# Attention values turned on VectorE and stored token-major, with later inversion beats and head-wise query loads

## The chip, the cores and the metric

The kernel runs on all 8 cores of one Trainium2 chip. Each core writes 256 of the 2,048 tokens of the output: two tiles of 128 rows. What spans all tokens (keys, values, the delta rule's state) each core works out for itself, so the cores don't exchange data in the stretches told of here. The metric is the device time in microseconds of the slowest core.

## The reference, cut to what matters

One decoder layer. The input, normalised, goes through one projection into three mixers A (gated delta rule), B (differential attention) and C (short convolution); each is gated, projected, merged and projected again. The change touches the values `v` of branch B, and the place of work for branch A.

```
proj = einsum('bld,dn->bln', rms_norm(x), w_in)
# A: per chunk of 64 tokens and head
lower = strict_tril((k*beta) @ k.T * decay)
sol = triangular_solve(I + lower, [v*beta, k*beta*exp(g)])   # blocks inverted
# B: per head, two maps m
s = q[m] @ k[m].T - slope * distance                          # causal
p = softmax(s[0]) - lam * softmax(s[1])
o = p @ v                                                     # v: tokens x 128
```

## The kernel before, in words

A float32 product is made of three matmuls of rounded parts (high x high, low x high, high x low: lines 1038 to 1040). A weight, once loaded, is split by ACT into its high part and by POOL (or VectorE) into its low part, both in `w_r`. Activations lie as features x tokens, `xT_hi` and `xT_lo`.

The program runs in stages: the delta rule's keys and values for all tokens (to about 225 us); then 32 **beats** (225 to 425 us), one for each block of 128 features x 512 tokens, K of four heads in beats 0 to 15 and V of four heads in beats 16 to 31; then "own" blocks of the core's 256 tokens and the loop over 16 chunks of the delta rule (425 to 648 us); attention, eight items j (head h = j // 2, tile t = j % 2), to 790 us; and the merge.

**A beat.** TensorE makes the block (24 x 3 matmuls of 128x512; one weight of a head serves four beats). VectorE takes the bank, scaled by the row norm (`tt` at line 1839): a K block into `raw`, a V block into `stage`. ACT stores it: a V block as one DMA of 128x512 into `v_saved` (features x tokens; line 1543). In beats 2 to 17 there also runs the **gram** of one chunk: TensorE turns `kT` (L1131), multiplies (L1044) into a bank, and VectorE multiplies that bank by `dec`, which frees it for the next gram; SP stores the result in `low_all` (L717).

**The inversions.** VectorE inverts the chunks' unit-triangular blocks in two batches of eight: batch 0 in six pieces, one a beat from beat `INV_FROM[0]` = 14, batch 1 in seven pieces from beat 21. A batch starts with a clearing of `inv_Tt` (L2005) and reads `inv_L`, which SP loads from `low_all` in pieces of 128 B (L726): for batch 0 as grams are stored, for batch 1 at once, when inverse 0 is done. After a batch ACT makes `inv_prod` (`invert_turn`), and SP stores `inv_Tt` and `inv_prod` into `diag` (L731, L734); batch 1 clears `inv_Tt` only when both stores of batch 0 have landed, and `xo_lo`, the low part of the core's own tokens (L2058), is made by VectorE only when those of batch 1 have. The own blocks on TensorE read `xo_hi` and `xo_lo`.

**What sets the order.** Each engine runs its program in order, as written by hand; waits are on semaphores. SP's queue issues all loads in one row: weights (`load_wide` L620, `load_own` L672), gram and inversion loads, keys, queries and values. The weights of a V head are requested by SP in the row in which the inversions' DMAs stand; those of block 24 stand behind the `inv_L` loads of batch 1. V blocks wait for their `stage` column by `block_free`, which counts the store four beats earlier.

**Attention.** For a head, K (64 partitions x 2 maps x 2,048, two DMAs of 1 MB, high and low) goes to one of two buffers `k_in` (`load_keys`, L694), the queries to `q_in` (`load_queries`, L689: head 0, and then the heads 1 to 3 at once), V to `v_in` (`load_values`, L698). TensorE turns V's 16 blocks of a head (`turn_values`, L1302), ACT copies them into `v_rows`; scores (L1290) go to VectorE and POOL (`biased`, `combine`), the probabilities are turned (`turn_probs`, L1313), and `weigh` (L1328) multiplies them with `v_rows`. Own blocks, two an item, fill the gaps. At a change of head a sum of squares is taken (L1336).

## Time and profile before

| | us |
|---|---|
| median of 3 runs (860.24 to 862.23) | 862.15 |
| profiled execution, device time | 857.95 |
| its span, slowest core (core 3) | 856.1 |
| the cores' spans | 843.9 to 856.1 |
| TensorE busy | 806.2 (94%) |
| VectorE, ACT, POOL busy | 469.0, 345.1, 367.1 |
| mean granted clock of the cores | 0.984 to 0.990 |

All rows below are of core 3, with times from the span's start. TensorE is the engine that is nearly always busy, so the list of its waits says where time is lost; the timelines of the other engines say why. A row `a <- b` of a wait names what came last. Idle time of the other engines costs nothing by itself.

### The profile page before, as it was taken

Reading aid. Unit: us, or ns where it says so; the run is one execution under the profiler, and the core shown is the slowest. Engines: PE = TensorE matmul, PEld = TensorE weight load, DVE = VectorE, ACT = ScalarE, POOL = GpSimd, SP = SyncE. Lnnn points to the kernel's source line nnn. Section 1 sums busy time; section 2 is a strip of 40 time slices with the busy share of each in tenths; the row PEclk is TensorE's granted clock in tenths of the full one; section 3 lists DMA queues with packets and bytes.
Section 4 is the critical chain, followed back from the end, with each engine's and each line's share of the span. In section 5 each row is a group of like instructions: output and inputs, shape, how many; then the busy total and the mean of one; then the engine's idle time right before and its main releaser. Section 6 shows DMA issues by size and latency. Waiting matters only on the chain.

```text
span 856.1 us, 13462 instructions; the slowest of 8 cores (843.9 to 856.1 us)
## 1 busy us (share of the span) xinstructions
PE 806.2 (94%) x5077; PEld 703.9 (82%) x5077; DVE 469.0 (55%) x910; ACT 345.1 (40%) x671; POOL 367.1 (43%) x221
## 2 busy tenths in 40 slices
PE   4999999999998896999989999999999699999997
PEld 3677888888886785888889999999989588989885
DVE  4883948655421226919573235455534545564994
ACT  5771212111463653410223342542234536556662
POOL 2772101111342444212347656666755646545520
PEclk9999999999999898999999999999999889999999
DMA  7521222123787988471596669965889747835881
GB/s 193 179 99 50 111 87 74 73 74 100 139 236 173 240 244 213 134 197 50 153 243 194 189 182 231 258 189 162 233 174 267 187 151 213 201 108 179 276 276 50
DMA packets 114192, 145.17 MB, mean 170 GB/s; under 512 B 32272, under 2 KB 80592, under 8 KB 110800
## 3 DMA queue, kind: packets, MB, share of 16 engines
q1 hardware_dynamic: 105984, 123.31, 52.8%
q10 hardware_dynamic: 8144, 21.01, 7.9%
q8 instruction: 41, 0.67, 0.3%
q14 instruction: 23, 0.19, 0.1%
HBM read 107.55 MB, written 36.73 MB: 169 GB/s over the span
## 4 chain that ended last, share of the span: by engine, by line
PE 76%; DMA 13%; DVE 4%; ACT 3%; issue 2%; SPq 1%; POOL 1%; DVEq 0%; ACTq 0%
PE bank L1038 18%; PE bank L1039 18%; PE bank L1040 18%; PE bank L1044 9%; DMA low_all<-dec 6%; PE bank L1290 2%; DMA k_in<-k_parts 2%; PE bank L1328 2%; PE bank L1078 2%; DVE s_buf L1842 1%; DMA w_slot<-w_own 1%; DMA ktok_all<-ktok_a 1%; PE bank L1265 1%; PE bank L1241 1%; PE bank L1313 1%
## 5 line engine op out<-in xcount | busy, mean ns | idle before, releaser
L918 POOL TENSOR_TENSOR w_r<-w_slot,w_r 128x1024 fp32r<-128x1024 f32 x68 | 172.0, 2530 | 219.6 <-ACT w_r L1431 217.1
L1038 PE MATMUL bank<-xT_hi,w_r 128*128 128x512 f32 x512 | 205.7, 402 | 11.1 <-DVE xT_lo L1842 9.0
L1040 PE MATMUL bank<-xT_hi,w_r 128*128 128x512 f32 x512 | 201.1, 393 | 0.0
L1039 PE MATMUL bank<-xT_lo,w_r 128*128 128x512 f32 x512 | 201.1, 393 | 0.0
L1431 ACT ACTIVATE w_r<-w_slot 128x1024 fp32r<-128x1024 f32 (+1 forms) x74 | 74.7, 1029 | 156.4 <-DMA w_slot<-w_full 76.2
L1038 PE MATMUL bank<-xo_hi,w_r 128*128 128x256 f32 (+1 forms) x448 | 131.9, 294 | 1.2 <-POOL w_r L918 0.8
L1039 PE MATMUL bank<-xo_lo,w_r 128*128 128x256 f32 (+1 forms) x448 | 127.1, 284 | 0.0
L1040 PE MATMUL bank<-xo_hi,w_r 128*128 128x256 f32 (+1 forms) x448 | 126.8, 283 | 0.0
L1038 PEld LDWEIGHTS bank<-xT_hi,w_r 128*128 128x128 f32 x512 | 97.5, 190 | 34.1 <-DVE xT_lo L1842 10.7
L1039 PEld LDWEIGHTS bank<-xT_lo,w_r 128*128 128x128 f32 x512 | 97.5, 190 | 20.5 <-issue 1.0
L1040 PEld LDWEIGHTS bank<-xT_hi,w_r 128*128 128x128 f32 x512 | 97.1, 190 | 20.7
L1038 PEld LDWEIGHTS bank<-xo_hi,w_r 128*128 128x128 f32 x448 | 85.3, 190 | 3.6 <-POOL w_r L918 1.3
L1039 PEld LDWEIGHTS bank<-xo_lo,w_r 128*128 128x128 f32 x448 | 85.1, 190 | 0.9 <-issue 0.5
L1040 PEld LDWEIGHTS bank<-xo_hi,w_r 128*128 128x128 f32 x448 | 85.2, 190 | 0.0
L1842 DVE SCALAR_TENSOR_TENSOR stage<-raw,vec,stage 128x2048 f32<-128x2048 f32 x24 | 66.6, 2777 | 0.9
L918 POOL TENSOR_TENSOR raw<-raw,stage 128x512 fp32r<-128x512 f32 x16 | 21.0, 1313 | 79.3 <-ACT stage L1431 79.3
L918 POOL TENSOR_TENSOR pairM<-low,consts 128x512 f32<-128x512 f32 x16 | 21.0, 1312 | 65.3 <-DMA ktok<-ktok_all 65.3
L1839 DVE TENSOR_TENSOR state<-state_d,bank 128x512 f32<-128x512 f32 x14 | 9.6, 688 | 64.6 <-PE bank L1044 64.6
L2213 DVE CUSTOM_DVE_ANT_0 s_buf<-bank,alibi 128x512 f32<-128x512 f32 x48 | 31.1, 686 | 23.0 <-PE bank L1290 22.9
L1839 DVE TENSOR_TENSOR raw<-bank,rs_pre 128x512 f32<-128x512 f32 x36 | 23.9, 685 | 34.0 <-PE bank L1040 29.9
L1842 DVE SCALAR_TENSOR_TENSOR xT_lo<-stage,vec,xT_hi 128x512 fp32r<-128x512 f32 x32 | 39.2, 1276 | 3.6 <-ACT xT_hi L1431 3.6
L1431 ACT ACTIVATE v_new<-bank 128x512 f32<-128x512 f32 x15 | 9.0, 597 | 79.2 <-PE bank L1044 79.2
(229 smaller groups left out, 1443.3 us busy)
## 6 DMA issues: line engine op xcount, KB each, us to landing
w_slot<-w_own SPq DMA_DIRECT2D x56, 512.0 KB, 5.6
kv_saved<-stage ACTq DMA_DIRECT2D x8, 1024.0 KB, 4.1
k_in<-k_parts SPq DMA_DIRECT2D x8, 1024.0 KB, 11.2
w_slot<-w_full SPq DMA_DIRECT2D x14, 512.0 KB, 4.5
stage<-x_pieces SPq DMA_DIRECT2D x6, 1024.0 KB, 5.8
wb_raw<-w_branch SPq DMA_DIRECT2D x24, 256.0 KB, 4.8
kT<-kv_saved SPq DMA_DIRECT2D x16, 256.0 KB, 6.8
dec<-cum_rows SPq DMA_DIRECT2D x16, 256.0 KB, 5.6
```

The costliest lines, as they stand in the source:

```text
L918: return pool.tensor_tensor(out_, a, b, op)
L1038: pe.matmul(dst, lhs[0], rhs[0], start=first, stop=False)
L1039: pe.matmul(dst, lhs[0], rhs[1], start=False, stop=False)
L1040: return pe.matmul(dst, lhs[1], rhs[0], start=False, stop=last)
L1044: last = pe.matmul(dst[:, h * P:(h + 1) * P], lhs[:, h, :], rhs[:, h, :], start=True, stop=True)
L1078: last = pe.matmul(bank[AB_BANK + rb][0:4 * H, :], w_ab[:, k, :], x[:, k, rb * R:(rb + 1) * R], start=start, stop=stop)
L1290: last = pe.matmul(bank[n % SCORE_BANKS][:, 0:w], q_in[:, h, m, part, t * P:(t + 1) * P].bitcast(F32R), k_in[h % 2][:, m, g * R:g * R + w] ...
L1328: last = pe.matmul(head_bank(h)[:, at:at + P], v_rows[:, b, :], probsT[j % 2][:, b, :], start=(b == 0), stop=(b == item_blocks(j) - 1))
L1431: return act.activation(out_, in_, func, **kw)
L1839: return dve.tensor_tensor(out_, a, b, op)
L1842: return dve.scalar_tensor_tensor(out_, a, s, b, op0, op1)
L2213: dve.tensor_tensor_reduce(s_buf[p][:, m, g * R:g * R + w], bank[n % SCORE_BANKS][:, 0:w], alibi[t][:, g * R:g * R + w], 1.0, -3e38, ALU.a ...
```

## The change

Five things are edited at once.

- **V blocks.** VectorE takes the bank into a scratch tile `v_turn_in`, waits for that, and transposes it, 32x32 block by block, into `stage` (one instruction of 128x512 more in each of 16 beats). ACT no longer stores in the block's beat but in the next one (`store_values(n - 1)`), with four DMAs of 32x16x32, so that `v_saved` lies as tokens x features.
- **Attention's values.** `turn_values` on TensorE (64 transposes) and `take_values` on ACT (16 copies) go; SP loads `v_rows`, now two buffers, straight from `v_saved` in rows of 512 B. The load for the next head is issued in the second item of a head.
- **Inversion beats.** They start at beats 15 and 23 instead of 14 and 21.
- **Keys and queries.** The two halves of K of head 1 are issued two and one own blocks earlier and apart; the queries of a head are loaded by themselves, 0.5 MB a head, and those of heads 2 and 3 just ahead of the K of that head.
- **Chunk 0** of the delta rule is loaded ahead of own weight 4 rather than behind it.

The core of the diff (counts of semaphores left out):

```diff
 BEATS = [(u, rb) for u in range(BEAT_UNIT, len(FULL)) for rb in range(RB)]
+V_BEATS = [n for n, (u, _) in enumerate(BEATS) if FULL[u][0] == "V"]
+STORES = {"K": 16 * 2, "V": 16 * SUBS}
 DECS = 4
 BATCH = 8
 GRAM_FROM = 2
-INV_FROM, INV_BEATS = (14, 21), (6, 7)
+INV_FROM, INV_BEATS = (15, 23), (6, 7)
 BLOCK_CHUNKS = (BATCH + 2, BATCH + 3, BATCH + 3, BATCH + 4)
...
         V_AT = room.at
-        v_in = room("v_in", [P, SEQ])
+        v_rows = [room("v_rows0", [P, TILES, P])]
         K1_AT = room.at
         k_in1 = room("k_in1", [P, MAPS, SEQ])
         assert room.at <= EARLY_END
         VR_AT = room.at
-        v_rows = room("v_rows", [P, TILES, P])
+        v_rows.append(room("v_rows1", [P, TILES, P]))
         S_AT = room.at
...
         k_parts = dram("k_parts", (2, H, P, SEQ))
-        v_saved = dram("v_saved", (H, P, SEQ))
+        v_saved = dram("v_saved", (H, SEQ, P))
         cum_rows = dram("cum_rows", (TILES, H, P))
...
             def load_values(h):
-                sp.dma_start(v_in[:, :], v_saved[h]).then_inc(A["v_ld"], 16)
+                need(sp, A["pv"], OWN_TILES * (h - 1))
+                sp.dma_start(v_rows[h % 2][:, :, :], v_saved[h].rearrange("(t p) f -> p t f", p=P)).then_inc(v_ld[h % 2][0], 16)
...
+            load_chunk(0)
             load_own(4)
-            load_chunk(0)
             for o in range(1, 4):
...
                         load_values(0)
+                    if c == TILES and o == CHUNK_OWNS[c][3]:
+                        load_keys(1, [0])
                 if c + 2 < TILES:
...
                     sp.wait_ge(own_evac, OWNS.index(("sb", H - 1, COL_SC + (H - 1) * P)) + 1)
-                    load_queries(1, H, A["q_rest_ld"])
+                    load_queries(1, 2, A["q_rest_ld"])
...
                         load_gates(d)
-                for o in att_owns(j):
+                h, t = j // OWN_TILES, j % OWN_TILES
+                for n, o in enumerate(att_owns(j)):
                     store_own(o - 1)
                     load_own(o + 4)
-                if j == -1:
-                    load_keys(1)
-                h, t = j // OWN_TILES, j % OWN_TILES
-                if t == 0 and 0 <= h < H - 1:
-                    sp.wait_ge(A["turned"], turns_to_values(h))
-                    load_values(h + 1)
+                    if n == 0 and j == -1:
+                        load_keys(1, [1])
+                    if n == 0 and t == 1 and 0 <= h < H - 1:
+                        if h == 0:
+                            delta_over(sp)
+                        load_values(h + 1)
                 if t == 1 and 0 <= h < H - 2:
                     sp.wait_ge(A["score"], scores_before(j + 1))
+                    load_queries(h + 2, h + 3, A["q_rest_ld"])
                     load_keys(h + 2)
...
                     pe.wait_ge(k_ld[h % 2], 32 * (h // 2 + 1))
-                    if h == 1:
-                        pe.wait_ge(A["q_rest_ld"], 32)
+                    if h:
+                        pe.wait_ge(A["q_rest_ld"], 32 * h)
                 for g in groups:
...
-            def turn_values(h, groups):
-                pe.wait_ge(A["v_ld"], 16 * (h + 1))
-                for g in groups:
-                    dst = turn_bank()
-                    for k in range(R // P):
-                        at = (g * (R // P) + k) * P
-                        last = pe.transpose(dst[:, k * P:(k + 1) * P], v_in[:, at:at + P], ident)
-                    last.then_inc(A["turn"], 1)
             def turn_probs(j, groups):
...
                     if t == 0:
+                        pe.wait_ge(v_ld[h % 2][0], v_ld[h % 2][1] + 16 * (h // 2 + 1))
                         need(pe, A["on"], h - 1)
                         if h:
                             pe.wait_ge(own_evac, TWO_BANK_OWNS)
                 at = t * P
                 blocks = [b for b in blocks if b < item_blocks(j)]
                 for b in blocks:
-                    last = pe.matmul(head_bank(h)[:, at:at + P], v_rows[:, b, :], probsT[j % 2][:, b, :],
+                    last = pe.matmul(head_bank(h)[:, at:at + P], v_rows[h % 2][:, b, :], probsT[j % 2][:, b, :],
                                      start=(b == 0), stop=(b == item_blocks(j) - 1))
...
                     turn_probs(j, late)
-                if t == 0 and 0 < h < H:
-                    own_part(owns[1], range(KT // 2))
-                    turn_values(h, early)
-                    own_part(owns[1], range(KT // 2, KT))
-                    turn_values(h, late)
-                else:
-                    for o in owns[1:]:
-                        own_block(o)
+                for o in owns[1:]:
+                    own_block(o)
                 if t == 0 and h:
...
                     act.wait_ge(*block_stored(n - RB))
-                if kind == "K":
-                    block_free(act, n)
-                    f(stage[0][:, cols].bitcast(F32R), raw[0][:, GDN_CONV - 1:][:, cols], ACT.Copy).then_inc(staged, 1)
-                    act.wait_ge(staged, len(CONVS) + n + 1)
-                    act.dma_start(k_parts[0, h, :, cols], stage[0][:, cols]).then_inc(store_by[n % RB][0], 16)
-                else:
-                    act.dma_start(v_saved[h, :, cols], stage[0][:, cols]).then_inc(store_by[n % RB][0], 16)
+                block_free(act, n)
+                f(stage[0][:, cols].bitcast(F32R), raw[0][:, GDN_CONV - 1:][:, cols], ACT.Copy).then_inc(staged, 1)
+                act.wait_ge(staged, len(CONVS) + n + 1)
+                act.dma_start(k_parts[0, h, :, cols], stage[0][:, cols]).then_inc(store_by[n % RB][0], 16)
+            def store_values(n):
+                u, rb = BEATS[n]
+                cols = slice(rb * R, (rb + 1) * R)
+                act.wait_ge(*block_stored(n - RB))
+                act.wait_ge(v_turned, vec_over + V_BEATS.index(n) + 1)
+                for s in range(SUBS):
+                    rows = slice(s * SUB, (s + 1) * SUB)
+                    act.dma_start(v_saved[FULL[u][1], cols, rows].rearrange("(b r) f -> r b f", r=SUB),
+                                  stage[0][rows, cols].rearrange("r (b f) -> r b f", f=SUB)).then_inc(store_by[n % RB][0], 16)
...
                     own_high(1)
-                beat_block(n)
+                if FULL[u][0] == "K":
+                    beat_block(n)
                 if 0 <= n - 1 < K_BEATS:
                     beat_low(n - 1)
+                if n - 1 >= K_BEATS:
+                    store_values(n - 1)
                 if n == K_BEATS + 2:
...
                     block_free(dve, BEATS.index((u, rb)))
-                    dst = stage[slot(u)][:, cols]
+                    need(dve, v_turned, vec_over + V_BEATS.index(BEATS.index((u, rb))))
+                    dst = v_turn_in[:, :]
                 else:
...
                 tt(dst, src[:, :], rs_block(rb), ALU.mult).then_inc(evac, 1)
+                if kind == "V":
+                    dve.wait_ge(evac, n + 1)
+                    dve.transpose(stage[0][:, cols], v_turn_in[:, :]).then_inc(v_turned, 1)
```

Where instructions move, the engine's own order shows it. First VectorE at the start of the first inversion, before (`dec` is the gram, `raw<-bank` a take):

```order
L1839 TENSOR_TENSOR dec_107<-bank,dec_107 128x512 [waits c_dec,c_gram]
L1839 TENSOR_TENSOR raw_92<-bank,rs_pre 128x512 [waits x_ld0,rs_ready,block_mm]
L2005 MEMSET inv_Tt 128x1024 [waits conv_done,stored1]
L2007 MEMSET inv_Tt 128x32 [waits c_inv_step]
L1839 TENSOR_TENSOR inv_prod<-inv_Tt,inv_L 128x31 [waits c_inv_step,c_inv_ld]
```

and now:

```order
L1827 TENSOR_TENSOR dec_108<-bank,dec_108 128x512 [waits c_dec,c_gram]
L1827 TENSOR_TENSOR raw_92<-bank,rs_pre 128x512 [waits x_ld0,rs_ready,block_mm]
L1830 SCALAR_TENSOR_TENSOR log_coef<-tab_lnss,tab_cumlnb 128x4 [waits c_ln]
L1830 SCALAR_TENSOR_TENSOR log_coef<-tab_lnss,tab_lnb 128x4
L1827 TENSOR_TENSOR dec_109<-bank,dec_109 128x512 [waits c_dec,c_gram]
L1827 TENSOR_TENSOR raw_92<-bank,rs_last 128x512 [waits x_ld1,rs_ready,block_mm]
L1997 MEMSET inv_Tt 128x1024 [waits conv_done,stored1]
L1999 MEMSET inv_Tt 128x32 [waits c_inv_step]
L1827 TENSOR_TENSOR inv_prod<-inv_Tt,inv_L 128x31 [waits c_inv_step,c_inv_ld]
```

One more gram and one more take now stand ahead of the clearing and of the first product, which waits for `inv_L`.

Second, ACT between the inversions, before (`w_r_87<-w_slot_75` is the high part of block 24's weights, and `inv_prod<-inv_Tt` is `invert_turn(0)`):

```order
L1543 DMA v_saved<-stage_96 128x512 [waits x_ld1,evac]
L1431 ACTIVATE inv_prod<-inv_Tt 128x1024 [waits c_inv_done]
L1543 DMA v_saved<-stage_96 128x512 [waits stored0,evac]
L1431 ACTIVATE w_r_87<-w_slot_75 128x1024 [waits block_mm,wf_ld0]
L1543 DMA v_saved<-stage_96 128x512 [waits stored1,evac]
```

and now:

```order
L1537 DMA v_saved<-stage_96 32x16x32 [waits vec_ld,x_ld1]
L1537 DMA v_saved<-stage_96 32x16x32 x3
L1418 ACTIVATE w_r_87<-w_slot_75 128x1024 [waits block_mm,wf_ld0]
L1418 ACTIVATE inv_prod<-inv_Tt 128x1024 [waits c_inv_done]
L1537 DMA v_saved<-stage_96 32x16x32 [waits vec_ld,stored0]
L1537 DMA v_saved<-stage_96 32x16x32 x3
```

The turn stands behind the weights' high part, and each V store is four DMAs, one beat later.

Third, SP at the start of attention, before (`k_in_177` is K of head 1, `gates` the stores of own blocks):

```order
L672 DMA w_slot_75<-w_own 128x1024 [waits own_mm]
L684 DMA gates<-gate_st_116 128x256 [waits own_evac]
L672 DMA w_slot_76<-w_own 128x1024 [waits own_mm]
L684 DMA gates<-gate_st_117 128x256 [waits own_evac]
L672 DMA w_slot_79<-w_own 128x1024 [waits own_mm]
L694 DMA k_in_177<-k_parts 64x2x2048 x2
L684 DMA gates<-gate_st_118 128x256 [waits own_evac]
L672 DMA w_slot_80<-w_own 128x1024 [waits own_mm]
L698 DMA v_in<-v_saved 128x2048 [waits a_turned]
```

and now (it is `k_in_178`):

```order
L672 DMA w_slot_80<-w_own 128x1024 [waits own_mm]
L684 DMA gates<-gate_st_116 128x256 [waits own_evac]
L672 DMA w_slot_75<-w_own 128x1024 [waits own_mm]
L694 DMA k_in_178<-k_parts 64x2x2048
L684 DMA gates<-gate_st_117 128x256 [waits own_evac]
L672 DMA w_slot_76<-w_own 128x1024 [waits own_mm]
L694 DMA k_in_178<-k_parts 64x2x2048
L684 DMA gates<-gate_st_118 128x256 [waits own_evac]
L672 DMA w_slot_79<-w_own 128x1024 [waits own_mm]
```

The halves of K are two and one own weights earlier, and the load of the values of head 1 no longer stands here.

## Rows read from the trace of the kernel before

**Rows 1.** Waits of TensorE: engine, line, waited for: us, times, longest

```profile
PE bank L1044 <- DVE dec L1839: 8.5, 2, 8.3
PE bank L1290 <- DMA k_in<-k_parts: 7.2, 1, 7.2
```

**Rows 2.** VectorE, 312 to 336 us: start, us, operation [idle before, releaser]

```profile
327.37 0.21 DVE L1839 TENSOR_TENSOR inv_prod<-inv_Tt,inv_L 128x31 f32<-128x31 f32 x1 [8.51 <-DMA inv_L<-low_all]
...
331.69 0.67 DVE L1839 TENSOR_TENSOR dec<-bank,dec 128x512 f32<-128x512 f32 x1
```

**Rows 3.** Windows: us, busy PE PEld DVE ACT POOL, PEclk, DMA share, GB/s

```profile
332.40:336.00 3.60, 3.58 (x13) 3.25 (x14) 3.60 (x15) 1.30 (x4) 2.22 (x1) 0.53 0.83 137
...
685.70:690.80 5.10, 5.06 (x20) 4.71 (x21) 3.65 (x6) 0.00 (x0) 0.92 (x1) 0.50 0.48 193
...
385.00:395.00 10.00, 10.00 (x46) 8.28 (x45) 10.00 (x45) 0.00 (x0) 0.00 (x0) 1.00 0.14 53
```

**Rows 4.** SP's queue, 340 to 416 us, as a timeline

```profile
367.52 1.27 SPq L620 DMA_DIRECT2D w_slot<-w_full  x1
...
370.91 1.14 SPq L734 DMA_DIRECT2D diag<-inv_prod  x1
...
415.60 0.52 SPq L734 DMA_DIRECT2D diag<-inv_prod  x1
```

**Rows 5.** ACT, 360 to 390 us, as a timeline

```profile
364.05 2.13 ACT L1431 ACTIVATE inv_prod<-inv_Tt 128x1024 f32<-128x1024 f32 x1 [6.04 <-DVEq L2033]
...
374.68 1.06 ACT L1431 ACTIVATE w_r<-w_slot 128x1024 fp32r<-128x1024 f32 x1 [8.51 <-DMA w_slot<-w_full]
```

**Rows 6.** POOL, 374 to 383 us, as a timeline

```profile
375.82 2.40 POOL L918 TENSOR_TENSOR w_r<-w_slot,w_r 128x1024 fp32r<-128x1024 f32 x1 [21.03 <-ACT w_r L1431]
```

**Rows 7.** VectorE, 360 to 452 us, as a timeline

```profile
370.63 0.69 DVE L1839 TENSOR_TENSOR stage<-bank,rs_pre 128x512 f32<-128x512 f32 x1 [4.75 <-PE bank L1040]
382.24 0.91 DVE L2005 MEMSET inv_Tt<- 128x1024 f32 x1 [10.92 <-DMA diag<-inv_prod]
...
422.50 1.33 DVE L2058 CAST xo_lo<-xT_lo 128x1056 fp32r<-128x1056 f32 x2 [2.22 <-DMA diag<-inv_prod]
```

**Rows 8.** TensorE, first matmul of the own blocks, as a timeline

```profile
424.83 0.28 PE L1038 MATMUL bank<-xo_hi,w_r 128*128 128x264 f32 x1
```

**Rows 9.** The page's DMA issues: count, KB each, us to landing

```profile
w_slot<-w_full SPq DMA_DIRECT2D x14, 512.0 KB, 4.5
```

**Rows 10.** VectorE by shape: operation, count | busy us, mean ns | idle before

```profile
L1842 DVE SCALAR_TENSOR_TENSOR xT_lo<-stage,vec,xT_hi 128x512 fp32r<-128x512 f32 x32 | 39.2, 1276 | 3.6 <-ACT xT_hi L1431 3.6
...
L1839 DVE TENSOR_TENSOR stage<-bank,rs_pre 128x512 f32<-128x512 f32 x12 | 8.2, 690 | 14.2 <-PE bank L1040 13.9 <-DVE inv_Tt L1839 0.2
```

**Rows 11.** DMA in 363.9 to 368 us: packets, MB, share of 16 engines

```profile
q1 hardware_dynamic: 2336, 0.30, 45.7%
```

**Rows 12.** The chain that ended last: time, us, what

```profile
665.36 0.87 PE bank L1302 x8
670.11 15.54 DMA k_in<-k_parts
```

**Rows 13.** SP's queue, 640 to 745 us, as a timeline

```profile
660.46 0.33 SPq L672 DMA_DIRECT2D w_slot<-w_own  x1
...
664.24 0.33 SPq L672 DMA_DIRECT2D w_slot<-w_own  x1
...
669.49 1.22 SPq L694 DMA_DIRECT2D k_in<-k_parts  x2
...
700.30 1.22 SPq L694 DMA_DIRECT2D k_in<-k_parts  x2
```

**Rows 14.** VectorE, 684 to 692 us, as a timeline

```profile
688.62 2.34 DVE L1842 SCALAR_TENSOR_TENSOR s_buf<-s_buf,att_small 128x2048 f32<-128x2048 f32 x1
```

**Rows 15.** The K loads issued in 695 to 720 us

```profile
DMA to landing us min/median/max: 9.5/11.7/13.9
```

**Rows 16.** TensorE at the first change of head, as a timeline

```profile
715.80 0.70 PE L1336 MATMUL bank<-sq_b,consts 128*128 128x256 f32 x2 [0.31 <-ACT v_rows L1431]
```

More of the change, by code:

```diff
@@ L182, in item_groups @@
     return -(-item_blocks(j) * P // R)
-def turns_to_values(h):
-    return (h + 1) * RB + sum(item_groups(j) for j in range(h * OWN_TILES + 1 if h else 0)) + max(0, h - 1)
 def turns_to_probs(j):
-    return max(1, (j + 1) // OWN_TILES) * RB + sum(item_groups(i) for i in range(j + 1)) + max(0, (j - 1) // OWN_TILES)
+    return sum(item_groups(i) for i in range(j + 1)) + max(0, (j - 1) // OWN_TILES)
 def scores_before(j):
@@ L289, in rs_block @@
             return rs_last[:, :] if rb == RB - 1 else rs_pre[:, rb * R:(rb + 1) * R]
+        v_turn_in = nc.alloc_sbuf_tensor_at("v_turn_in", [P, R], F32, offset=GATE_AT)
         def own_columns(block, slot):
@@ L463, in build @@
         vec_ld, small_ld = sem("vec_ld"), sem("small_ld")
+        v_turned, vec_over = vec_ld, 16
         x_ld = sems("x_ld", 2)
@@ L479, in build @@
         qa_done, qa_st = sem("qa_done"), sems("qa_st", 2)
-        x_ld_over = [64 + sum(32 if FULL[u][0] == "K" else 16 for u, _ in BEATS[n::RB]) for n in (2, 3)]
+        x_ld_over = [64 + sum(STORES[FULL[u][0]] for u, _ in BEATS[n::RB]) for n in (2, 3)]
         gate_out = [(s, 0) for s in sems("gate_out", 2)] + list(zip(x_ld, x_ld_over)) + [(small_ld, 80)]
@@ L504, in build @@
                                         "turned", "pv", "sq", "rs", "on", "y",
[L505 to L506 removed]
+                                        "alibi", "alibi_ld", "q_ld", "q_rest_ld")}
+        k_ld, v_ld = sems("k_ld", 2), [(sem("v_ld"), 0), (cum_stored, 16)]
         M = {n: sem("m_" + n) for n in ("wo_hi", "wo_lo", "y_hi", "y_lo", "wb_hi", "wb_lo", "wb_lo_dve", "mm",
@@ L527, in block_stored @@
         def block_stored(n):
-            pairs = [32 if FULL[BEATS[m][0]][0] == "K" else 16 for m in range(n % RB, n + 1, RB)]
+            pairs = [STORES[FULL[BEATS[m][0]][0]] for m in range(n % RB, n + 1, RB)]
             return store_by[n % RB][0], store_by[n % RB][1] + sum(pairs)
@@ L844, in load_wb @@
                     sp.wait_ge(A["score"], scores_before(OWN_TILES * (H - 1)))
-                    sp.wait_ge(A["turned"], turns_to_values(H - 1))
+                    sp.wait_ge(A["pv"], OWN_TILES * (H - 1))
                 elif n < WB_SLOTS:
@@ L1349, in _ @@
             pe.wait_ge(Q["rs"], 2 * OWN_TILES)
-            turn_values(0, early)
             for o in owns[1:]:
                 own_block(o)
-            turn_values(0, late)
             for j in range(ITEMS + 1):
@@ L1628, in _ @@
                           ).then_inc(xo_done, 1)
+            store_values(len(BEATS) - 1)
             full_over(act)
@@ L1711, in turned @@
                   ).then_inc(A["turned"], 1)
-            def take_values(h, groups):
-                need(act, A["pv"], OWN_TILES * h)
-                for g in groups:
-                    turned(v_rows[:, g * (R // P):(g + 1) * (R // P), :])
             def exps(j, m):
@@ L1757, in _ @@
             early, late = range(RB // 2), range(RB // 2, RB)
-            for m, groups in enumerate((early, late)):
+            for m in range(MAPS):
                 exps(0, m)
-                take_values(0, groups)
             for j in range(ITEMS + 1):
@@ L1781, in _ @@
                         y_high(b)
-                if t == 0 and 0 < h < H:
-                    take_values(h, early)
                 if t == 0 and h:
                     head_squares(h - 1)
-                if t == 0 and 0 < h < H:
-                    take_values(h, late)
                 if t == 0 and h:
```

2 lines of the change are left out of this document (removed).

## The prediction

> **What bounds the kernel now.** I read the list of what TensorE waited for first, since TensorE is busy for 94% of the span: a change pays only where it removes TensorE work or one of that engine's few waits. Two lines bear on this edit [rows 1]: 8.3 us in one piece behind VectorE's `dec`, and 7.2 us behind a K load. The rest of the stretch that is edited, 225 to 446 us, is TensorE work without a gap.
>
> Then VectorE's timeline around the first wait [rows 2]. After beat 14's take VectorE clears `inv_Tt` and stands 8.51 us for `inv_L`, to 327.37; one piece of inversion follows, and the `dec` that frees TensorE's bank comes only at 331.69. The windows show the price behind it: from 332.4 to 336.0 the granted clock is 0.53 [rows 3], the lower of its two levels, after 8 us in which TensorE stood; 3.6 x 0.47 = 1.7 us of work are lost. The K stall has the same tail: granted clock 0.50 in 685.7 to 690.8, so 2.5 us lost.
>
> Last the chain behind both inversions, on SP, ACT, POOL and VectorE [rows 4 to 7]. Inverse 0 ends at 364.0, where ACT starts on `inv_prod`. SP then issues four `inv_L` loads, the weight load of block 24 (367.52), and the two inverse stores, the second at 370.91. That store lands just ahead of VectorE's next clear (382.24, after 10.92 us of waiting), the second store of inverse 1 is issued at 415.60, and when it has landed VectorE makes `xo_lo` (422.50, 1.33 us: done at 423.83). TensorE starts the own blocks, which read `xo_lo`, at 424.83 [rows 8]. So this side chain has 1.0 us of slack, although VectorE is at 10.00 of 10 us from 385 to 395 [rows 3]. That is the place on which the prediction turns.
>
> **Part 1, the beats.** With the first inversion at beat 15, VectorE makes the next `dec` and take before it clears. The loads of `inv_L` don't move (their issue hangs on SP and the gram stores), so the first product still starts at about 327.4, and the first piece, 4.2 us [rows 2], now ends ahead of the `dec` of one gram later, at 331.7. TensorE would want that bank at about 331.0 (it stopped 8.3 before that `dec` was done at 332.4, so at 324.1; then 1.3 of gram and a block of 5.44, the spacing of two takes, 4.75 + 0.69 [rows 7]). Some 1.4 us of waiting stay, and 8.3 - 1.4 = 6.9 us, plus at most 1.7 of clock, are gained: 7.5 us of lead.
>
> What is late next is block 24. Its weights are queued on SP behind the `inv_L` loads that wait for inverse 0, landed 7.1 us after issue (367.52 to ACT's start at 374.68), and went through ACT 1.06 and POOL 2.40 to 378.2 [rows 4 to 6]. Before, TensorE began block 24 at 424.83 - 8 x 5.44 = 381.3, 3.1 us later than that. Now inverse 0 has five takes with turns inside it and ends about 1.0 us later, weights are ready at 379.2, and TensorE arrives at 381.3 - 7.5 = 373.8: a new wait of 5.4 us. Of 7.5 us of lead 2.1 are left, and the clock takes up to 1.7 of them.
>
> The rest doesn't matter if `xo_lo` comes later than the last block, and it does. First, ACT's `invert_turn(0)` now stands behind that weight's high part, so it starts at 375.7 + 1.06 = 376.8 if the load takes 7.1 us again, or at 374.1 if it takes 4.5 (the median of these loads [rows 9]). It takes 2.13, and the store behind it 6.9 (415.60 to 422.5, a store in a quiet queue): 383.1 to 385.8 against 382.2, +0.9 to +3.6, taken +2.3. Second, inverse 1 has six takes between its pieces, each now followed by a 128x512 transpose. The trace shows none. An operation added to a full engine cannot cost less than nothing; the cast of 128x1056 took 0.66, which is 0.33 for 512 columns [rows 7]; a two-input multiply of 128x512 takes 1.28 and the take itself 0.69 [rows 10]. I take 0.69, as it has the same shape and one input: 6 x 0.69 = 4.1, with 2.0 and 7.7 as ends. `xo_lo` is then done at 423.83 + 2.3 + 4.1 = 430.2 (426.7 to 435.1), and the own blocks start at 430.2 instead of 424.83: **+5.4 (+1.9 to +10.3)**. TensorE stands some 5 us for it, and by the tails above loses 0 to 1.7 of clock, taken 1.2. Part 1 is **+6.6 (+1.9 to +12.0)**: the stall is closed and the time is handed on to two new waits. That chunk 0 is loaded ahead of an own weight moves both by an issue or so: 0, within 1.5 either way.
>
> The stores: 512 pieces of 128 B in each of four DMAs, 2,048 a beat. The nearest rows are the `inv_L` reads, also of 128 B [rows 11]: 2,336 packets at 45.7% of 16 engines over a window of 4.1 us, 4.1 x 16 x 0.457 / 2,336 = 12.8 ns of an engine each, so a beat's store is 1.6 us of all 16 engines, inside a beat of 5.44. Writes are not reads, so this is open upward (rival C). The page "DMA: Bandwidth & Descriptors" of the Trainium skill (Specifications) says that below 512 B a DMA does a read-modify-write and misses line rate; if that doubles a piece, an estimate by the rule is 3.3 us a beat, still hidden, and the sum stays.
>
> The later store costs nothing by itself: four stage columns rotate, so a store put off by a beat still has about two beats (11 us) until its column is written again. ACT's four issues a beat (about 1.3 us) sit on an engine that mostly waits there.
>
> **Part 2, attention.** TensorE loses 64 transposes, eight in 0.87 us on the chain [rows 12]: 16 a head, 1.75 us. At a change of head the sum of squares also waited for ACT's last `v_rows` copy, 0.31 us [rows 16]: 2.0 together.
>
> K of head 1 was issued as a pair at 669.49 and ended 15.54 us after 670.11 [rows 12, 13]. Now the halves go behind the own weights that SP issued at 660.46 and 664.24 [rows 13], so at about 660.9 and 664.6. The second should land some 9.5 to 15.5 us later, at 674 to 680; TensorE wants it at 685.74 - 7.2 - 1.75, near 676.8. So the 7.2 go nearly all, the 2.5 of clock too, and 1.75 of turns for head 0: 11.5. What is late next is the turn of item 1's probabilities: VectorE's combine of 2.34 us, at 688.62 before [rows 14], stands behind the next scores and a scaling on POOL, and comes forward by less, by an estimate from those two durations to 685 to 687 on the old clock. That gives back about 3.9: **-7.6 (-5.0 to -9.5)**.
>
> At heads 2 and 3 K was issued at 700.30 and its second half landed 13.9 us after its issue at about 700.9 [rows 13, 15], 714.8; TensorE was ready for it right behind the squares of 715.80, at about 716.2 [rows 16]: 1.3 us of slack. Now 0.5 MB of queries goes first in the same queue. Half of the 4.4 us between the landings of 1 MB and of the next [rows 15] is 2.2, with the issues 2.5. TensorE is 2.0 earlier, so it waits 2.5 + 2.0 - 1.3 = 3.2: +1.2 net each instead of -2.0. The last change of head has no K load ahead of it: -2.0. Part 2 is -7.6 + 2 x 1.2 - 2.0 = **-7.2 (-11 to -4)**. The ends: queries that cost K nothing, and a K of head 1 that lands at 680.
>
> Values loaded as 512 B rows are issued one item ahead or more; nothing waits for them in this sum.
>
> **Sum.** +6.6 - 7.2 = -0.6 on the profiled 857.95 (856.1 of span and 1.85 around it), that is 857.35. The profiled run lies 4.2 below the median of the runs, so on that median: 862.15 - 0.6 = **861.5**.
>
> **Rivals.**
> A. The forecast, within about 3.5 either way: 858 to 865. For it: the 1.0 us of slack and VectorE's full windows.
> B. Both new waits are short: transposes at the cast's price, block 24's weights after 4.5 us, queries out of K's way. Then +1.9 to +4 and -8 to -11, together about -6.5 (to -9): 855.6. For it: DMA has quiet stretches, and loads there vary twofold. Against: VectorE at 10.00.
> C. The small writes are slow. Place: `block_free`, VectorE's take waiting for its stage column. From 5.44 x 16 / 2,048 = 42 ns of an engine a piece on, a beat's store no longer fits a beat and every V beat stretches; at 51 ns (four times the read) 6.5 - 5.44 = 1.1 a beat, 17 us over the V beats: 878, and more above. Against: the reads at 12.8. The page's rule named above would be its reason.
> D. Slower by the second inversion alone: transposes near 1.28, or the late turn and store at their far end. It decides from `xo_lo` at about 433.5 on; there part 1 is +9.9 (3.3 more than taken) and the sum +2.7. At the far end with -5 of attention: +7. Middle +5: 867.
> E. The turned V is simply another order of the same waits: a value load now lands late for `weigh`. That would be 1 to 3 us a head, 2 to 8 in all; the loads have a full item, so I give it little and count it with D.
>
> **Chances.** A 0.38, B 0.30, C 0.09, D with E 0.23. About 0.3%, 2.6 us, is what a measurement of this kernel can tell from no change. Faster by more: B and 0.10 of A, 0.40. Within: 0.20 of A and 0.03 of D, 0.23. Slower: 0.08 of A, 0.20 of D, 0.09 of C, 0.37. The likeliest case has 858 to 865; the range that holds 8 in 10 takes in B and D and leaves out C and the tails: 851 to 872.
>
> **What would show it.** In the changed profile: the 8.3 us line behind `dec` shrunk to 1 to 2; a wait of 4 to 6 us behind POOL's `w_r` near 374; `xo_lo` ending near 430 and TensorE waiting for it by name; the transpose's own duration (0.33 to 1.28 decides B, A or D); no wait of VectorE for a stage column. In attention: the 7.2 us K line gone, combine of item 1 starting at 685 to 687 relative to the old clock, and two new waits near 3 us for `k_in` or `q_in` at heads 2 and 3. It is wrong if TensorE starts the own blocks earlier than before, or if heads 2 and 3 don't wait.

## The result and the profile after

The changed kernel is slower: ratio 1.0056 to the kernel before, 95% interval 1.0032 to 1.0081 (median 865.89 us; ratios here and below leave disturbed runs out). On 862.15 us that is +4.8 us (2.8 to 7.0), where the prediction had -0.6. The stated range holds the time, the sign is wrong.

The engines' totals say little: in its profiled execution TensorE is still busy for 94%. The same core as before, core 3 (span 859.6 us), is read below; line numbers have moved (TensorE's by four, VectorE's `tt` from L1839 to L1827). First what TensorE waited for (us in total, times, longest), as in [rows 1]:

```profile
PE bank L1294 <- DMA k_in<-k_parts: 10.3, 3, 5.7
...
PE bank L1042 <- DVE xo_lo L2050: 4.8, 1, 4.8
...
PE bank L1042 <- POOL w_r L922: 3.7, 1, 3.7
...
PE bank L1048 <- DVE dec L1827: 1.1, 3, 0.7
```

The 8.3 us behind `dec` are gone. In their place stand block 24's weights (POOL) with 3.7 and `xo_lo` with 4.8, and K is waited for three times instead of once. VectorE's timeline, which answers to [rows 2, 7]:

```profile
326.31 0.21 DVE L1827 TENSOR_TENSOR inv_prod<-inv_Tt,inv_L 128x31 f32<-128x31 f32 x1 [4.36 <-DMA inv_L<-low_all]
...
385.05 0.91 DVE L1997 MEMSET inv_Tt<- 128x1024 f32 x1 [7.05 <-DMA diag<-inv_prod]
...
427.84 2.54 DVE L2050 CAST xo_lo<-xT_lo 128x1056 fp32r<-128x1056 f32 x2 [5.00 <-DMA diag<-inv_prod]
```

The second inversion starts 2.8 us later than before (382.24) and `xo_lo` is done at 430.4, against 423.8. TensorE starts the own blocks with it:

```profile
430.43 0.59 PE L1042 MATMUL bank<-xo_hi,w_r 128*128 128x264 f32 x1 [4.85 <-DVE xo_lo L2050]
```

ACT and SP show the order of [rows 4, 5] turned round: the turn of inverse 0 stands behind the weights' high part, and its store is issued at 379.57 instead of 370.91:

```profile
376.63 1.06 ACT L1418 ACTIVATE w_r<-w_slot 128x1024 fp32r<-128x1024 f32 x1 [21.05 <-DMA w_slot<-w_full]
...
377.60 1.95 ACT L1418 ACTIVATE inv_prod<-inv_Tt 128x1024 f32<-128x1024 f32 x1
```

```profile
371.17 1.36 SPq L620 DMA_DIRECT2D w_slot<-w_full  x1
...
379.57 0.53 SPq L735 DMA_DIRECT2D diag<-inv_prod  x1
...
423.34 0.52 SPq L735 DMA_DIRECT2D diag<-inv_prod  x1
```

One operation that the trace before did not have, by shape (count, busy us, mean ns, idle before):

```profile
L1875 DVE STREAM_TRANSPOSE stage<-v_turn_in 128x512 f32<-128x512 f32 x16 | 11.4, 712 | 0.5
```

And one kind of DMA, the stores of values, in 395 to 415 us (packets, MB, share of 16 engines):

```profile
q10 hardware_dynamic: 6485, 0.81, 26.5%
```

That is 20 x 16 x 0.265 / 6,485 = 13.1 ns of an engine for a piece of 128 B, as the reads took 12.8 [rows 11]. The page "DMA: Bandwidth & Descriptors" of the Trainium skill (Specifications) says that below 512 B a DMA does a read-modify-write. In these rows a written piece cost about what a read piece cost, so the doubling that the prediction allowed for does not show.

The core that ends last changes from run to run, so the stages are compared as means of the eight cores, each from the first instruction of its kind on TensorE:

| us, mean of 8 cores | before | after | forecast change |
|---|---|---|---|
| V blocks begin (beat 16) | 329.9 | 322.5 | -7.5 |
| block 24 begins | 377.4 | 376.6 | -2.1 |
| own blocks begin | 421.0 | 426.5 | +5.4 |
| first scores | 656.5 | 663.2 | +6.6 |
| first scores to first change of head | 54.6 | 47.7 | -9.6 |
| first to second change | 28.7 | 30.5 | +1.2 |
| second to third | 29.1 | 30.8 | +1.2 |
| last core stage begins (merge) | 783.9 | 787.3 | -0.6 |

The lead of TensorE comes, and is all but gone by block 24, but by another road than worked out: from beat 16 to block 24 TensorE waited 2.6 us a core for kT loads and 1.5 for block 24's weights, and the kernel before waited for neither there. Attention gains in its first stretch, loses in the next two, and gains far less in all than forecast. One profiled execution scatters by some 3 us in the beats (kT loads land early or late). Three executions with these beats (this one, e5, e6 below) have the own blocks at 426.5, 427.2 and 430.4; two with the beats of before (that one, e11) at 421.0 and 422.3.

### The profile page after: what moved, and what is told of

Its sections match the earlier page's. It is cut to its first block, busy times and chain, and to the rows that moved or that the text cites. A ratio compares the mean times of both kernels' runs of the same rounds, so it can differ in the third digit from the quotient of the medians.

```text
span 864.1 us, 13395 instructions; the slowest of 8 cores (844.4 to 864.1 us)
## 1 busy us (share of the span) xinstructions
PE 809.6 (94%) x5013; PEld 704.9 (82%) x5013; DVE 495.1 (57%) x926; ACT 336.5 (39%) x655; POOL 362.4 (42%) x221
## 4 chain that ended last, share of the span: by engine, by line
PE 60%; DMA 17%; DVE 12%; issue 4%; ACT 3%; SPq 2%; POOL 1%; ACTq 0%; DVEq 0%; POOLq 0%
PE bank L1042 14%; PE bank L1043 14%; PE bank L1044 14%; PE bank L1048 9%; DMA low_all<-dec 4%; DMA k_in<-k_parts 3%; DVE inv_prod L1827 3%; DMA ktok_all<-ktok_a 2%; DVE inv_Tt L1827 2%; DVE xT_lo L1830 2%; DVE gated L1827 1%; PE bank L1082 1%; DMA kT<-kv_saved 1%; PE bank L1294 1%; DMA stage<-x_pieces 1%
## 5 line engine op out<-in xcount | busy, mean ns | idle before, releaser
L922 POOL TENSOR_TENSOR w_r<-w_slot,w_r 128x1024 fp32r<-128x1024 f32 x68 | 168.4, 2476 | 244.1 <-ACT w_r L1418 231.4
L1042 PE MATMUL bank<-xo_hi,w_r 128*128 128x256 f32 (+1 forms) x448 | 133.8, 299 | 8.5 <-DVE xo_lo L2050 5.8
L1043 PE MATMUL bank<-xo_lo,w_r 128*128 128x256 f32 (+1 forms) x448 | 129.3, 289 | 0.0
L1042 PEld LDWEIGHTS bank<-xT_hi,w_r 128*128 128x128 f32 x512 | 98.5, 192 | 37.7 <-DVE xT_lo L1830 12.6
L1044 PE MATMUL bank<-xo_hi,w_r 128*128 128x256 f32 (+1 forms) x448 | 128.8, 287 | 0.0
L1044 PEld LDWEIGHTS bank<-xT_hi,w_r 128*128 128x128 f32 x512 | 98.3, 192 | 21.1
L1042 PEld LDWEIGHTS bank<-xo_hi,w_r 128*128 128x128 f32 x448 | 87.6, 196 | 11.5 <-DVE xo_lo L2050 6.3
L1043 PEld LDWEIGHTS bank<-xo_lo,w_r 128*128 128x128 f32 x448 | 87.4, 195 | 1.0 <-issue 0.5
L1044 PEld LDWEIGHTS bank<-xo_hi,w_r 128*128 128x128 f32 x448 | 87.5, 195 | 0.0
L922 POOL TENSOR_TENSOR raw<-raw,stage 128x512 fp32r<-128x512 f32 x16 | 17.5, 1093 | 77.5 <-ACT stage L1418 77.5
L1827 DVE TENSOR_TENSOR state<-state_d,bank 128x512 f32<-128x512 f32 x14 | 9.6, 688 | 65.5 <-PE bank L1048 65.5
L1830 DVE SCALAR_TENSOR_TENSOR xT_lo<-stage,vec,xT_hi 128x512 fp32r<-128x512 f32 x32 | 45.3, 1473 | 1.0 <-ACT xT_hi L1418 1.0
L1827 DVE TENSOR_TENSOR raw<-bank,rs_pre 128x512 f32<-128x512 f32 x36 | 23.8, 685 | 33.8 <-PE bank L1044 30.9
```

The lines of the kernel that those rows point to most:

```text
L922: return pool.tensor_tensor(out_, a, b, op)
L1042: pe.matmul(dst, lhs[0], rhs[0], start=first, stop=False)
L1043: pe.matmul(dst, lhs[0], rhs[1], start=False, stop=False)
L1044: return pe.matmul(dst, lhs[1], rhs[0], start=False, stop=last)
L1827: return dve.tensor_tensor(out_, a, b, op)
L1830: return dve.scalar_tensor_tensor(out_, a, s, b, op0, op1)
```

## The experiments

Two theories. The **chain theory**: the own blocks start when inversion, turn, store and `xo_lo` are through, so TensorE's lead is worth nothing and each microsecond on that chain counts. The **queue theory**: K of the heads is late because of what goes ahead of it in SP's queue. Rivals stand in the expectations. All ratios are to the kernel before on the same chip (e1 to e4, e5 to e8 and e9 to e12 had a chip each); "own" is the mean start of the own blocks.

| kernel | ratio, 95% interval | own | scores to 1st, to 2nd, to 3rd change |
|---|---|---|---|
| changed | 1.0056, 1.0032 to 1.0081 | 426.5 | 47.7, 30.5, 30.8 |
| e1 changed, beats 14 and 21 | 1.0108, 1.0061 to 1.0156 | 430.0 | 47.9, 30.8, 31.8 |
| e2 before, beats 15 and 23 | 0.9996, 0.9966 to 1.0026 | 424.1 | 53.9, 28.7, 29.4 |
| e3 changed, short transposes | 1.0004, 0.9973 to 1.0034 | 423.7 | 48.0, 31.1, 31.3 |
| e4 changed, turn first | 1.0042, 1.0009 to 1.0076 | 427.6 | 48.1, 30.0, 31.1 |
| e5 changed, K before values | 1.0085, 1.0051 to 1.0119 | 427.2 | 49.5, 32.0, 32.0 |
| e6 changed, queries early | 0.9985, 0.9952 to 1.0018 | 430.4 | 47.4, 27.4, 28.0 |
| e7 changed, weights ahead | 1.0032, 1.0005 to 1.0060 | 422.4 | 47.9, 30.6, 32.3 |
| e8 e5 + e6 + e7 | 0.9984, 0.9946 to 1.0022 | 423.2 | 50.5, 27.9, 28.7 |
| e9 e6 + e7 | 0.9929, 0.9893 to 0.9966 | 421.7 | 47.7, 28.2, 27.1 |
| e10 e2, weights ahead | 0.9973, 0.9954 to 0.9991 | 421.3 | 54.4, 28.8, 29.0 |
| e11 before, K earlier | 0.9998, 0.9973 to 1.0023 | 422.3 | 52.8, 28.7, 29.1 |
| e12 e9, store first, beat 22 | 0.9953, 0.9917 to 0.9988 | 423.4 | 47.5, 27.1, 27.9 |

**The beats put back (e1).**

```diff
-INV_FROM, INV_BEATS = (15, 23), (6, 7)
+INV_FROM, INV_BEATS = (14, 21), (6, 7)
```

> The changed kernel with the inversion beats put back to 14 and 21; all else as changed. Chain theory (the side chain inversion, turn, store, xo_lo sets the start of the own blocks, whatever TensorE's lead is): the wait behind dec comes back at 7 to 9 us, the waits for block 24's weights and for xo_lo shrink to 0 to 1 and 0 to 4 us, the own blocks start at 424 to 427 us (mean of the cores; 426.5 in the changed kernel), and the time is 862 to 867, within 4 us of the changed kernel's 865.9. Rival (the stall is worth its own length): TensorE's lead of 7 us is lost for good and the time is 872 to 874.

Neither held cleanly. The stall came back (8.6 us on core 3), but the own blocks began at 430.0, not 424 to 427, and what TensorE waited for there was not `xo_lo` but its weights (POOL's `w_r`, 5.1 us a core): ACT made their high parts late, on core 3 after 5.4 and 10.4 us of waiting in its own stores of the last values. The next own blocks then waited 4.9 us a core behind VectorE's `q_raw`, against 1.9 in the changed kernel, and 241.7 us passed to the first scores instead of 236.6. The time, 871.5 by the ratio, lies between the two theories, at the rival's side: with transposes in the beats the later start of the inversions looks worth having, by about 4.5 us, though the two intervals overlap.

**The beats alone (e2),** the same line in the kernel before, 14 and 21 to 15 and 23.

> The kernel before with the inversion beats at 15 and 23 alone; no transposes on VectorE, values still turned by TensorE. Chain theory: the stall behind dec shrinks from 8 to about 1 us, but the turn behind block 24's weights and the later second inversion put xo_lo 1 to 4 us later, so the own blocks start 0 to 3 us later than the 421.0 us of before and the time is 861 to 866. Rival (the beats' move is the part that pays, the transposes take it away): own blocks start 5 to 7 us earlier and the time is 854 to 857.

As the chain theory has it: own blocks at 424.1, time unchanged. The move by itself closes the stall (0 to 1.7 us are left) and hands it all on, to kT loads, to block 24's weights (1.6 us a core) and to `xo_lo` (2.4).

**Short transposes (e3).**

```diff
-dve.transpose(stage[0][:, cols], v_turn_in[:, :])
+dve.transpose(stage[0][:, rb * R:rb * R + SUB], v_turn_in[:, 0:SUB])
```

> The changed kernel with each transpose on VectorE cut from 512 to 32 columns, so most values are not turned or stored rightly; the stores with their 2,048 small pieces a beat stay. Chain theory: each of the five turns inside the first inversion and six inside the second costs about 0.6 us less; xo_lo and the own blocks come 4 to 7 us earlier (419.5 to 422.5 on the mean) and the time is 859 to 862. Rival (the small stores, not the turns, make the beats late): the own blocks start where they did, 426.5, and the time stays at 864 to 867.

Each took 0.21 instead of 0.71 us. The own blocks start at 423.7, 2.8 earlier (4 to 7 had been forecast) and where e2 has them with no transpose at all; the wait for `xo_lo` is 2.1 to 3.4 us a core instead of 4.8 to 6.9, and the time is back at that of before (1.0004; the two intervals just touch). The stores were the same, so it is VectorE's 16 transposes, not the small stores, that cost about 0.5%.

**The turn first (e4),** two statements of ACT exchanged.

```diff
+                if n == INV_FROM[0] + INV_BEATS[0]:
+                    invert_turn(0)
                 if rb == 1 and BEAT_UNIT < u < len(FULL) - 1:
                     wide_high(WIDE.index(u + 1))
-                if n == INV_FROM[0] + INV_BEATS[0]:
-                    invert_turn(0)
```

> The changed kernel with ACT's turn of the first inversion put ahead of the high part of block 24's weights. Chain theory: the turn starts when inverse 0 ends, 5 to 8 us earlier, its store lands 3 to 6 us earlier behind the weight loads in the queue, VectorE clears for the second inversion 2 to 4 us earlier, and so the own blocks start 2 to 4 us earlier; time 862 to 864. Rival (the second inversion is bound by beat 23 or by the loads in the queue ahead of the store): own blocks within 1 us of 426.5 and the time 865 to 867.

Inconclusive in time (the intervals overlap). The wait for `xo_lo` fell from 4.8 to 6.9 us a core to 2.6 to 4.5, but block 24 waited more, up to 4.7, as its high part now stood behind the turn. What one wait lost the other took.

**Weights ahead of `inv_L` (e7).**

```diff
                     load_own(1)
+                    load_blocks(1)
...
-                if c - 2 == TILES - 1:
-                    load_blocks(1)
```

> The changed kernel with SP's loads of inv_L for the second inversion moved behind the weights of block 24 and of the first two own blocks. Chain theory: those weights no longer wait for inverse 0, so TensorE's wait at block 24 (0 to 3.7 us) goes, ACT turns inverse 0 when it ends, its store lands 4 to 7 us earlier, and the own blocks start at 420 to 423 us instead of 426.5; time 860 to 863. Rival (the second inversion's seven beats are the bound, as each needs its take): the wait for xo_lo grows by what block 24's wait loses, own blocks at 425 to 427, time 864 to 867.

Block 24's wait is gone on all cores and the own blocks start at 422.4, 4.1 earlier: the chain theory's place. TensorE, with its lead kept, still waits 4.1 to 6.7 us for `xo_lo`. In time it is 1.0032, less than hoped: 2 us below the changed kernel, with intervals that overlap, so a gain in time is not shown by this run alone. SP's queue there (core 3): the turned store is issued at 364.58, 15 us earlier than in the changed kernel:

```profile
359.29 3.24 SPq L727 DMA_DIRECT2D inv_L<-low_all  x4
362.57 1.96 SPq L732 DMA_DIRECT2D diag<-inv_Tt  x1
364.58 0.58 SPq L735 DMA_DIRECT2D diag<-inv_prod  x1
```

**Queries early (e6).**

```diff
                 if t == 1 and 0 <= h < H - 2:
                     sp.wait_ge(A["score"], scores_before(j + 1))
-                    load_queries(h + 2, h + 3, A["q_rest_ld"])
                     load_keys(h + 2)
+                if t == 0 and 0 <= h < H - 2:
+                    load_queries(h + 2, h + 3, A["q_rest_ld"])
```

> The changed kernel with the queries of heads 2 and 3 loaded one item earlier, in the stretch in which SP's queue is idle, and no longer ahead of K. Queue theory (0.5 MB ahead of K costs it 2.2 to 2.5 us): the waits for K of heads 2 and 3 fall from 1.8 to 4.9 us each to 0 to 2.5, the time by 3 to 5 us, to 861 to 863. Rival (K's own 2 MB behind the release of its buffer is the whole cause): waits stay within 1 us and the time at 865 to 867.

The queue theory, and more: the second and third stretch fell from 30.5 and 30.8 to 27.4 and 28.0, and the ratio from 1.0056 to 0.9985, 6 us, with intervals apart. The waits for K of heads 2 and 3 fell from 2.9 us a core to 0.7. On core 3 the three waits for K shrank from 10.3 to 6.3:

```profile
PE bank L1295 <- DMA k_in<-k_parts: 6.3, 3, 2.5
```

**K before the values (e5)** and **K earlier alone (e11).** e5 changes the order of three loads:

```diff
                         early_over(sp)
-                        load_values(0)
+                        load_keys(1, [0])
                     if c == TILES and o == CHUNK_OWNS[c][3]:
-                        load_keys(1, [0])
+                        load_keys(1, [1])
...
                     if n == 0 and j == -1:
-                        load_keys(1, [1])
+                        load_values(0)
```

e11 is the kernel before with

```diff
+                    if c == TILES and o == CHUNK_OWNS[c][3]:
+                        load_keys(1, [0])
...
-                if j == -1:
-                    load_keys(1)
+                    if n == 0 and j == -1:
+                        load_keys(1, [1])
```

> The changed kernel with the two halves of K of head 1 issued ahead of the values of head 0 (same three places, other order). Queue theory (K of head 1 is late because 1 MB of values in 512 B rows goes ahead of it): K lands 4 to 6 us earlier, its wait falls from 2 to 5.7 us to 0 to 1, the time falls by 2 to 4 us, to 862 to 864 (865.9 in the changed kernel); the values of head 0 land by the time that the first product needs them. Rival (the loads of own weights and the stores beside it set K's landing): wait of 2 us or more stays, time 865 to 867.

> The kernel before with the two halves of K of head 1 issued where the changed kernel issues them, and nothing else. Queue theory (K is short of bandwidth, not of an earlier issue): the wait falls from 5.6 to 7.2 us only to 2 to 5, the stretch from the first scores to the first change of head from 54.6 to 51 to 53, the time to 858 to 861. The prediction's step (the wait goes but for about 1 us, the rest is given back to the probabilities): wait 0 to 1.5, stretch 48 to 50, time 855 to 858.

Both theories fell on the first head. In e5 TensorE no longer waits for its K (the 0 to 1.5 us before these scores are behind VectorE), yet the stretch is 1.8 us longer and the time no better. In e11 K's second half landed 13.5 us after its issue on core 3 (665.19 to 678.64) and no core waits for it any more, so the queue wasn't the limit there, and still the stretch fell by 1.8 us only (54.6 to 52.8) and the time not at all. A new wait has come, in e11 on core 3:

```profile
690.24 1.09 PE L1315 MATMUL bank<-consts,s_buf 128*128 128x128 f32 x8 [3.61 <-DVE s_buf L1844]
```

```profile
685.74 4.44 DVE L1844 SCALAR_TENSOR_TENSOR s_buf<-s_buf,att_small 128x2048 f32<-128x2048 f32 x1 [0.58 <-POOL s_buf L1017]
```

TensorE turns item 1's probabilities 3.6 us late, because the combine takes 4.44 us instead of the 2.34 of [rows 14]. The reason shows in e5, where it took as long. POOL, then VectorE:

```profile
691.42 1.97 POOL L1019 TENSOR_SCALAR s_buf<-s_buf,att_small 128x2048 f32<-128x2048 f32 x1 [0.82 <-DVE att_small L1827]
693.35 6.74 POOL L922 TENSOR_TENSOR w_r<-w_slot,w_r 128x1024 fp32r<-128x1024 f32 x2
```

```profile
693.43 4.44 DVE L1830 SCALAR_TENSOR_TENSOR s_buf<-s_buf,att_small 128x2048 f32<-128x2048 f32 x1 [0.55 <-POOL s_buf L1019]
```

POOL begins the first of two weight splits 0.08 us ahead of the combine; a split alone takes 2.40 [rows 6], the pair took 6.74, and the combine its own 2.3 plus about one split. With K early, scaling, split and combine fall together. The page "SBUF — State Buffer" of the Trainium skill (SBUF: two separate sides) names this pair: VectorE with two inputs in SBUF and GpSimd (POOL) share a port pair, and whoever starts first holds it for its whole instruction. These rows agree (4.44 - 2.34 = 2.1 against 2.4 of one split).

It is not a matter of core 3. In the three kernels with K of head 1 at its old place (before, e2, e10) item 1's combine took 2.34 us on 23 of 24 cores and 2.47 on the other; in the eleven with K early it took 4.3 to 4.5 on 85 of 88. And it hangs on which of the two begins first. At item 3 of the changed kernel (core 3) the combine did, by 0.06 us; it kept its 2.34, and POOL's two splits took 7.03:

```profile
722.55 2.34 DVE L1830 SCALAR_TENSOR_TENSOR s_buf<-s_buf,att_small 128x2048 f32<-128x2048 f32 x1
722.61 7.03 POOL L922 TENSOR_TENSOR w_r<-w_slot,w_r 128x1024 fp32r<-128x1024 f32 x2 [2.84 <-ACT w_r L1418]
```

In e11 item 1's combine thus begins 2.0 us earlier after the first scores than before (25.3 against 27.3, mean of the cores) and ends no earlier (29.7 against 29.6). The long form could have been read ahead of the change, at item 3 of the kernel before (core 3):

```profile
718.50 2.38 POOL L918 TENSOR_TENSOR w_r<-w_slot,w_r 128x1024 fp32r<-128x1024 f32 x1 [2.98 <-ACT w_r L1431]
718.57 4.46 DVE L1842 SCALAR_TENSOR_TENSOR s_buf<-s_buf,att_small 128x2048 f32<-128x2048 f32 x1
```

No run moved POOL's splits away, so what that would give is open.

**Together (e8, e9), the beats of before (e10), the store first (e12).** e8 is e5, e6 and e7 at once; e9 leaves e5 out; e10 puts e2's beats and e7's order of loads into the kernel before; e12 is e9 with

```diff
-INV_FROM, INV_BEATS = (15, 23), (6, 7)
+INV_FROM, INV_BEATS = (15, 22), (6, 7)
...
                     load_own(1)
-                    load_blocks(1)
                 if n == INV_FROM[0] + INV_BEATS[0]:
                     store_inverse(0)
+                    load_blocks(1)
```

> All three orders of loads together: weights ahead of inv_L, K of head 1 ahead of the values, queries an item earlier. If the three causes are apart, their gains add: 4 to 6 in the beats, 2 to 4 and 3 to 5 in attention, less what the item chain holds back; time 853 to 858, below the 862.15 of the kernel before. If attention is bound by the chain of scores, combine and turned probabilities once K is there, only half of its part shows: 857 to 861.

> The changed kernel with two orders of loads put right: queries of heads 2 and 3 an item earlier, and block 24's weights ahead of inv_L. If the two are apart, their ratios to the kernel before (0.9985 and 1.0032, against 1.0056 of the changed kernel) multiply to 0.996: 857 to 860, own blocks at 421 to 424 us, 118 to 120 us from the first scores to the merge. Rival (the gain of the beats is lost again in the chunk loop): as with the queries alone, 860 to 862.

> The kernel before with inversion beats 15 and 23 and block 24's weights ahead of inv_L; no transposes on VectorE. Chain theory: without the turns on VectorE the second inversion ends some 4 to 5 us earlier than in the changed kernel with the same order of loads (own blocks at 422.4 there), so the own blocks start at 417 to 420 us, 1 to 4 earlier than the 421.0 of before, and the time is 858 to 861. Rival (xo_lo is bound by the beats themselves): own blocks at 423 to 425 as with the beats alone, time 861 to 864.

> As e9_queries_wide, with the store of inverse 0 ahead of the inv_L loads on SP and the second inversion at beat 22. Chain theory: the store lands 2 to 3 us earlier and the second inversion starts 1 to 3 us earlier; own blocks at 419.5 to 422, time 856 to 859. Rival (the later inv_L loads take over as the bound): own blocks and time as e9_queries_wide within 1 us.

e8 stays at 0.9984 with a first stretch of 50.5, as e5 had made it longer; without e5, **e9 beats both kernels: 0.9929 (0.9893 to 0.9966)**, by the ratios 6.1 us below before and 11 below the changed one; the two gains multiplied (0.996) lie within that interval. Its waits on core 3:

```profile
PE bank L1294 <- DMA k_in<-k_parts: 5.4, 3, 2.6
PE bank L1042 <- DVE xo_lo L2050: 4.9, 1, 4.9
```

e10 is as the chain theory has it in time (0.9973, 859.8) though its own blocks at 421.3 miss their window by a microsecond; each core waits 1.6 to 1.9 us there, not 4 to 7, without the transposes. e12 is no better than e9, with own blocks 1.7 us later and 239.2 us from there to the first scores against 237.9. The rival named the cause: the second inversion began 3.0 us earlier on the mean, but VectorE then stood 3.6 to 5.6 us a core for `inv_L`.

## Why the prediction was wrong

**What held.** The stall behind `dec` shrank to 0.7 us on core 3 (forecast 1.4) and up to 1.7 on others. The transpose took 0.712 us (0.69). The turn stood behind the weights' high part and the second inversion began 2.8 us later (2.3); it took 36.0 us against 31.1, 4.9 more with six turns (4.1). `xo_lo` was done at 430.4 (430.2). That these agree so closely on core 3 is partly luck: the last store was waited for 4.5 us from its issue and not 6.9, and the cast took 2.54 us and not 1.33. On the mean the own blocks came 5.5 us later (5.4), the first scores 6.7 (6.6). Rival C fell by the 13.1 ns a piece and by e3. K of heads 2 and 3 was waited for by 2.9 us each on the mean of the cores (3.2).

**What part 1 missed**, without much harm to its sum: block 24's wait was 0 to 3.7 us, 1.5 on the mean (5.4), as TensorE had already lost part of its lead to the kT loads, which I had not counted. And the later store was not free: on core 3 the high parts of two own weights came behind ACT's last stores (424.68 to 434.8), and TensorE waited 1.9 us a core behind VectorE's `q_raw`, which it hardly did before. That the one comes of the other is read from the order; no run moved these stores, and chunk 0's earlier load was not tried by itself either.

**What failed is part 2**: -7.2 forecast, outside its own bounds of -11 to -4. Over the five kernels with the changed attention (changed, e1, e3, e4, e7) the time from first scores to merge is 125.1, over three with that of before (before, e2, e10) 127.2: **-2.1**. With +6.7 of part 1 that makes +4.6, and the measured is +4.8. Step by step:

- The first stretch was to fall by 9.6 (7.6 and the 2.0 of the first change of head) and fell by 6.4 (54.3 to 47.9 on those means). The step that failed is "so the 7.2 go nearly all". K's second half was issued where the prediction had it, 4.3 us after the first scores, and landed 14.4 us later on the mean (18.6 on core 3, 12.2 to 14.7 on the others), inside the forecast 9.5 to 15.5. But a landing at the late end, 680, is 3.2 us after the 676.8 at which TensorE wants K, and the sum put that wait at nothing. In the changed kernel 2.0 us of 6.2 stayed on the mean (5.7 on core 3). The values were not in its way there: on core 3 they had landed at 668.55, and the second half was issued at 670.30.
- The giving back was named rightly, the combine, but mis-sized. It came forward by 3.9 us after the first scores, but it does not keep its 2.34 us: it runs into POOL's splits, takes 4.4 and ends only 1.9 us earlier. Even where K's wait goes altogether, e11 shows what the earlier K is worth: 1.8 us, where 7.6 less 1.75 had been put down.
- The transposes are worth about the 2.0 a change of head that the sum has. Without queries ahead of K (e6, e9, e12) the second and third stretch are 27.6 and 27.7, so -1.1 and -1.5 against 28.7 and 29.2, and 0.8 and 0.6 us of waiting for K are still in them.
- With the queries ahead of K the second and third stretch were to grow by 1.2 each and grew by 1.9 and 2.3 (five kernels against three). The waits were as forecast, 3.0 us each; what the sum put at nothing is the clock behind them. The granted clock over these stretches is 0.95 and 0.94 in the five kernels and 1.00 before, 1.6 and 1.8 us of full-speed time; for the first head the prediction had counted such a tail. In all the queries cost 3.0 and 3.8 in place of 3.2 each and turned two gains into two losses. Loaded earlier (e6), they leave a kernel level with the one before (its interval holds 1), so the loss hangs on them.

So none of the rivals came in as told. D's place was right but not its point: `xo_lo` ended at 430.4, not beyond 433.5, and the sum was slower because attention gave less. I priced a wait by its length and its next waiter by an old duration.

## What to carry to other kernels

A wait that is closed is worth what the next gate leaves of it: here a side chain with 1.0 us of slack took back all of 7 us (e2), and 0.7 us more a beat on its engine cost 0.5% (e3). When a load is split and put where it is used, look for what it now stands ahead of in its queue: 0.5 MB of queries cost 6 us; moving them one item earlier won that back, and with block 24's weights put right as well (e9) the kernel beat both. And a step that comes forward meets other neighbours: its duration at the old place does not hold there, but the same step beside the same neighbour may stand elsewhere in the trace, as the 4.46 us of item 3 did.

## What the runs showed of the hardware

A 128x2048 combine on VectorE took 2.34 us with POOL idle and 4.44 with a weight split of POOL begun 0.08 us ahead of it; begun 0.06 us ahead of the splits it kept its 2.34, and the two splits took 7.03. The cast to `xo_lo` took 1.33 us with POOL idle against 2.54 next to a split. A store in pieces of 128 B took 13.1 ns of a DMA engine a piece, a read 12.8. A transpose of 128x512 (32x32 blocks) took 0.712 us, 0.21 for 32 columns.
